# Reordering the last expert's pieces around expert 30's down products in a float32 mixture-of-experts kernel

### Which function is being tuned?

```python
def expert_block(args):
    xb, e = args                         # up to 128 rows of one expert
    gate = xb @ w_gate[e] + b_gate[e]    # 1024 x 1024
    up = xb @ w_up[e] + b_up[e]
    gate = jnp.minimum(gate, 7.0)
    up = jnp.clip(up, -7.0, 7.0)
    glu = gate * jax.nn.sigmoid(1.702 * gate)
    return (glu * (up + 1.0)) @ w_down[e] + b_down[e]
...
out = segment_sum(y_buf * gate_buf[:, None], tok_buf, ...)
```

### What was edited?

The order for the last expert becomes g0 to g5, d0, g6, g7, d1, d2, d3 (before: g0 to g5, d0, g6, d1, g7, d2, d3), where the d pieces are expert 30's. The fold of the up product stands behind d1, the turning of expert 31's activation behind d2; its result goes to `xh` instead of `hh`, which d3 of expert 30 still reads. The six products whose result nobody reads (`tensor_hold`) are gone. The bias products of the join move, and ScalarE's and VectorE's steps move with the order.

```diff
--- before.py
+++ after.py
@@ -340,7 +340,8 @@
             return [("g", p) for p in range(8)]
         if e == E:
             return [("d", p) for p in range(4)]
-        return [(a[0], int(a[1])) for a in "g0 g1 g2 g3 g4 g5 d0 g6 d1 g7 d2 d3".split()]
+        row = "g0 g1 g2 g3 g4 g5 d0 g6 d1 g7 d2 d3" if e + 1 < E else "g0 g1 g2 g3 g4 g5 d0 g6 g7 d1 d2 d3"
+        return [(a[0], int(a[1])) for a in row.split()]
 
     W1, W2 = w_in[0], w_in_2[0]
     n_v, n_u, n_q, n_k, n_o = (slot(W1, c0, 4) for c0 in (1024, 2056, 0, 512, 1536))
@@ -936,15 +937,17 @@
             P.wait_ge(s_ys, e)
             if e == 0:
                 P.wait_ge(s_spk, 1)
-        rows_by_columns(n_d[e, p], p, 4, hh, hl, 0 if p else t_mid[e] + 1, small(e)).then_inc(s_mm, 1)
+        rows_by_columns(n_d[e, p], p, 4, hh if e + 1 < E else xh, hl, 0 if p else t_mid[e] + 1, small(e)).then_inc(s_mm, 1)
         if p == 0 and small(e + 1):
             P.wait_ge(s_low, fold["gate", e + 1])
             tensor_fold(0, egl).then_inc(s_fold, 1)
         if p == 0 and e + 2 < E:
             tensor_turn_rows(e + 2)
-        if p == 3 and small(e + 1):
+        if p == (3 if e + 2 < E else 1) and small(e + 1):
             P.wait_ge(s_low, fold["up", e + 1])
             tensor_fold(2, eul).then_inc(s_fold, 1)
+        if p == 2 and e + 2 == E:
+            tensor_turn_mid(E - 1)
 
     def tensor_experts():
         P.wait_ge(s_tall, 16)
@@ -955,10 +958,6 @@
         for e in range(E + 1):
             if e == E:
                 tensor_down_bias(0)
-                tensor_hold(6, 3)
-                tensor_turn_mid(E - 1)
-                tensor_down_bias(1, (0,))
-                tensor_hold(3, 3)
             for what, p in items(e):
                 if what == "g":
                     tensor_gate_up(e, p)
@@ -973,12 +972,6 @@
         for hf in halves:
             mm(PS[:, 2 * j + hf, :], GtT[:, j], bd[:, 512 * hf:512 * hf + 512], True, True)
 
-    def tensor_hold(bank, times):
-        P.wait_ge(s_lo, n_d[E - 1, 0] + 1)
-        P.wait_ge(s_tl, t_rows[E - 1] + 1)
-        for _ in range(times):
-            mm(PS[:, bank, :], foldw, WH[buf[n_d[E - 1, 0]]][:, 0], True, True)
-
     def tensor_last(j, part, end):
         for hf in range(2):
             last = P.matmul(PS[:, 2 * j + hf, :], lastw[:, j], part[:, hf], start=False, stop=end, skip_group_check=True)
@@ -994,13 +987,14 @@
         unit(n_v2 + kh, kh, c, 2, by_token(h3, l3))
 
     def tensor_join():
-        tensor_down_bias(1, (1,))
+        tensor_down_bias(1, (0,))
         P.wait_ge(s_last, 3)
         P.wait_ge(s_ys, E)
         tensor_last(0, yh, False)
-        tensor_last(1, yh, False)
+        tensor_down_bias(1, (1,))
         P.wait_ge(s_last, 4)
         tensor_last(0, yl, True)
+        tensor_last(1, yh, False)
         tensor_last(1, yl, True)
         tensor_down_bias(2)
         tensor_last(2, yh, False)
@@ -1343,7 +1337,6 @@
         for e in range(E + 1):
             if e == E:
                 scalar_out(E - 2)
-                scalar_turn8(t_mid[E - 1], hh, E - 1)
             for what, p in items(e):
                 if (what, p) == ("g", 0) and small(e) and e >= 3:
                     scalar_out_low(e - 2)
@@ -1351,8 +1344,10 @@
                     scalar_gate_low(e)
                 if (what, p) == ("d", 1) and e + 1 < E:
                     scalar_rows(e + 1)
-                if (what, p) == ("d", 2) and small(e):
+                if (what, p) == ("d", 2 if e + 1 < E else 1) and small(e):
                     scalar_up_low(e)
+                if (e, what, p) == (E - 1, "d", 3):
+                    scalar_turn8(t_mid[E - 1], xh, E - 1)
                 high(ahead(n_g[e, p] if what == "g" else n_d[e - 1, p]))
                 if (what, p) == ("g", 2 if small(e) else 0) and e >= 2:
                     scalar_out(e - 2)
@@ -1900,14 +1895,15 @@
         vector_further_count()
         for e in range(E + 1):
             if e == E:
-                vector_turn8(t_mid[E - 1], hh, hl, E - 1)
                 vector_last()
             for what, p in items(e):
                 if (what, p) == (("d", 1) if e else ("g", 7)) and e + 1 < E:
                     vector_turn8(t_rows[e + 1], xs if small(e + 1) else xh, xl, e + 1)
-                if (e, what, p) == (E - 1, "d", 3):
+                if (e, what, p) == (E - 1, "d", 2):
                     vector_up(E - 1)
                     vector_glu(E - 1)
+                if (e, what, p) == (E - 1, "d", 3):
+                    vector_turn8(t_mid[E - 1], xh, hl, E - 1)
                 low(ahead(n_g[e, p] if what == "g" else n_d[e - 1, p]))
                 if (what, p) == ("g", 0) and e:
                     vector_up(e - 1)
```

### What does the profiler show before the change?

How to read it: one execution, slowest core, us unless ns; L and a number is a source line. 1 busy time by engine, 2 the same in 40 slices (tenths; PEclk the granted TensorE clock), 3 DMA queues, 4 the chain that set the end, 5 groups by cost and what they waited for, 6 DMA issues and landing times.

```text
span 1673.7 us, 19532 instructions
## 1 busy us (share of the span) xinstructions
PE 1609.6 (96%) x7495; PEld 1301.5 (78%) x7495; DVE 1351.4 (81%) x1059; ACT 1194.3 (71%) x932; POOL 239.6 (14%) x170
## 2 busy tenths in 40 slices
PE   8999979999999999999999999999999999999998
PEld 6877867777877877877877877877776887788886
DVE  4576689999999999999999999999997535864343
ACT  5354358888888888888898898898894366763232
POOL 2502037131121121121111111112010000000000
PEclk9999989999999999999999999999999999999999
DMA  8412379999999999999999999999994512114311
GB/s 295 136 51 76 124 278 334 406 404 415 414 406 417 411 409 415 408 413 408 410 416 403 411 412 406 410 412 399 403 395 134 188 64 76 51 57 176 101 63 51
DMA packets 97343, 487.86 MB, mean 291 GB/s; under 512 B 14645, under 2 KB 16365, under 8 KB 48096
## 3 DMA queue, kind: packets, MB, share of 16 engines
q1 hardware_dynamic: 82848, 463.69, 69.4%
q0 software_dynamic: 10480, 18.17, 4.2%
q10 hardware_dynamic: 3920, 4.72, 0.8%
HBM read 478.00 MB, written 25.08 MB: 301 GB/s over the span
## 4 chain that ended last, share of the span: by engine, by line
PE 76%; DVE 13%; ACT 6%; issue 3%; DMA 1%; DVEq 0%; ACTq 0%
PE PS L574 68%; ACT WH L1129 5%; DVE WL L1503 4%; DVE low L1503 4%; PE PS L835 3%; PE PS L1050 1%; DVE eu L1865 1%; DVE eu L1870 1%; PE PS L849 1%; PE PS L606 1%; DVE hl L1856 1%; DMA h2d<-HV 1%; PE PS L1064 1%; PE PS L705 0%; PE PS L1043 0%
## 5 line engine op out<-in xcount | busy, mean ns | idle before, releaser
L1129 ACT ACTIVATE WH<-land 128x2048 fp32r<-128x2048 f32 x210 | 396.5, 1912 | 134.6 <-PE PS L574 134.0
L1129 ACT ACTIVATE WH<-ring 128x2048 fp32r<-128x2048 f32 x216 | 407.7, 1912 | 87.3 <-PE PS L574 82.9
L1503 DVE TENSOR_TENSOR low<-ring,WH 128x2048 fp32r<-128x2048 f32 x194 | 437.1, 2287 | 19.5 <-ACT WH L1129 18.6
L1503 DVE TENSOR_TENSOR WL<-land,WH 128x2048 fp32r<-128x2048 f32 x190 | 427.5, 2287 | 20.4 <-ACT WH L1129 19.6
L2223 POOL DMA_INDIRECT accd<-ys,lists x28 | 60.2, 2149 | 742.6 <-ACT ys L1337 734.0
L574 PE MATMUL PS<-WH,xh 128*128 128x512 f32 x512 | 161.0, 396 | 4.1 <-DVE low L1503 1.9
L574 PE MATMUL PS<-WH,hh 128*128 128x512 f32 x512 | 147.4, 389 | 0.0
L574 PE MATMUL PS<-WH,xs 128*128 128x512 f32 x512 | 144.4, 405 | 1.8 <-DVE xs L1854 1.8
L574 PE MATMUL PS<-WH,xl 128*128 128x512 f32 x512 | 137.2, 390 | 0.0
L574 PEld LDWEIGHTS PS<-WH,xs 128*128 128x128 f32 x512 | 98.1, 195 | 22.0 <-issue 2.2
L574 PE MATMUL PS<-h,WH 128*128 128x512 f32 x288 | 113.4, 394 | 0.0
(11 more groups left out here) (443 smaller groups left out, 2975.8 us busy)
## 6 DMA issues: line engine op xcount, KB each, us to landing
land<-in_w_up_dram SPq DMA_DIRECT2D x71, 1024.0 KB, 9.8
ring<-in_w_down_dram SPq DMA_DIRECT2D x71, 1024.0 KB, 10.6
ring<-in_w_gate_dram SPq DMA_DIRECT2D x66, 1024.0 KB, 10.7
land<-in_w_gate_dram SPq DMA_DIRECT2D x62, 1024.0 KB, 11.2
ring<-in_w_up_dram SPq DMA_DIRECT2D x57, 1024.0 KB, 10.2
land<-in_w_down_dram SPq DMA_DIRECT2D x57, 1024.0 KB, 10.8
ring<-in_w_in_dram SPq DMA_DIRECT2D x19, 1024.0 KB, 13.0
land<-in_w_in_dram SPq DMA_DIRECT2D x13, 1024.0 KB, 5.4
```

The source lines that it names most:

```text
L1129: A.activation(WH[buf[n]], lands[spot[n]], ACT.Copy).then_inc(s_hi, 1)
L1503: V.tensor_tensor(WLn[n], lands[spot[n]], WH[buf[n]].bitcast(F32), SUB).then_inc(s_lo, 1)
```

### How fast was the old version?

| | |
|---|---|
| median of 3 runs | 1674.03 us (1672.72 to 1676.4) |
| profiled execution, its own time | 1675.01 us |
| its span | 1673.7 us |
| granted TensorE clock, mean | 0.986 |
| TensorE busy | 1609.6 us (96%) |
| VectorE busy | 1351.4 us (81%) |
| ScalarE busy | 1194.3 us (71%) |

### What did the forecast say?

Only TensorE's gap between expert 30's last down products (1254.44 us) and expert 31's first (1260.50) was at stake; up and glu 1.5 us earlier, then 5.25 us instead of 3.07, gave 0.7 us later: 1674.7 us, range 1671.8 to 1678.6.

### What happened to the run time?

Change in run time: +0.23%.

| | before | changed |
|---|---|---|
| median of 20 runs | 1674.89 us (1672.26 to 1676.69) | 1678.28 us (1673.81 to 1685.48) |
| ratio to before | | 1.0023, 95% interval 1.0014 to 1.0032 |
| runs above 1680 us | 0 of 20 | 7 of 20 |
| profiled execution | 1675.01 us, span 1673.7 | 1675.33 us, span 1674.0 |

The changed kernel is 0.23% slower, about 3.9 us, and its times are spread wider. The profiled execution is one of its shortest (only 0.3 us over the one of before), so its span alone does not show the loss.

The account below looks back on a forecast made before the run.

Parts of the forecast that it names:

- 0.7 was forecast: Expert 31's first down product: begins at about 1261.2 us instead of 1260.50, 0.7 us later than before.
- the wait: TensorE after d2, near 1252.6 us: idles about 3.3 us until VectorE's up and glu end near 1255.9.
- The step that failed: TensorE's new idle stretch: 1674.7 us counts no clock loss there; chance 0.72 for within 0.2%.
- the strongest way to be clearly slower: Idle stretch lowers TensorE's clock to 1.2 GHz over about 7 us, costing 3.5 us more: 1678.3 us; slower by over 0.2%: 0.18.
- the 2.9 of the sum: Expert 30's piece d3, behind the turning: twelve products 0.227 us apart, 2.9 us.
- The removed idle products stood in waits and free nothing by themselves: TensorE's idle products: removing them gives back no time by itself.
- The handover was sized at 1.25 us: Between d3 and expert 31's first down product: ScalarE's output copy of expert 30 with its handover, 1.25 us.
- 5.25 were forecast: From glu's end to the first down product: turning 1.1, d3 2.9, output copy with handover 1.25; 5.25 us, before 3.07.
- The reordered join products lie in waits and cost nothing: Join behind the last expert: its reordered products stand in waits and cost nothing.

Follow-up runs that it names:

- the fourth execution of the changed kernel: Changed kernel profiled again with only a wait on a constant in the untaken overflow branch; 1678.71 us, span 1677.4 us.
- the second: Changed kernel measured again with only a wait on a constant in the untaken overflow branch; its profiled execution took 1674.48 us, span 1673.2 us.

### Why was the prediction wrong?

The prediction forecast 1674.7 us and no change by over 0.2%. The measured 1678.28 us lies near the upper end of its range, but the kernel became slower by 0.23%, beyond what the runs leave uncertain. In every profile of the changed kernel the last expert's first down product begins at 1262.3 to 1263.0 us instead of 1260.50; counted from ScalarE's copy of the same expert's gate product (its first write of `eg`), which comes ahead of the pieces that change places, that is 2.4 to 2.6 us late, where 0.7 was forecast.

- **The main cause.** VectorE subtracts the second down piece of expert 31 ahead of the two instructions that make expert 31's activation (`vector_up` and `vector_glu`, up and glu for short). So TensorE waits 3.0 us in front of the turning (the transposition of that activation) and the granted clock falls to 0.50 behind the wait; and behind the turning now stand expert 30's last down piece (d3) and four bias products. With up and glu put one piece earlier on VectorE, and nothing else, the wait was 0.31 us, the first down product began at 1258.05 us, and the kernel took 1672.79 us, 5.1 us less than the changed kernel beside it (1677.9) and 0.11% less than before. The prediction had the wait rightly: it had glu ending near 1255.9 us, and the trace has 1255.14, in an execution that ran 0.5 us ahead of the one before up to there.
- **The step that failed** was that the clock would not fall in the likeliest case; the prediction kept that for "the strongest way to be clearly slower", at 1678.3 us and with a chance of 0.18. All five profiles of the changed kernel have the clock at 0.50 for about 3.4 us right after the wait. Piece d3 took 4.6 us instead of the 2.9 of the sum in the profile of 1675.33 us. With eleven idle products in the wait the clock stayed at 1.00 and d3 ended 1.6 us earlier behind the turning. The Trainium skill (TensorE: Matmul & The Clock Gate, HAM oscillation — how this bites in real kernels) works out the penalty of a low stretch as its length times one half. By that, as an estimate, 3.4 us cost 1.7 us, and the 1.4 to 1.6 us measured on this path are close to it. Not every low stretch has this price: up to that gate copy the profile of the changed kernel has 40.9 us at the low clock and the one of before 34.1, and the changed one was 0.5 us ahead there.
- **That the measured median meets the 1678.3 us of this rival is luck.** It was made up of 7 us at the low clock in one place on top of a first down product 0.7 us late (the terms give 1678.2). The runs had 3.4 us of it behind the wait, a start that was late by other terms too, and a join in which it differs from execution to execution.
- **"The removed idle products stood in waits and free nothing by themselves"** was true and missed what they did. Taken out of the kernel before, with no other change, they made it slower, 1678.11 us (ratio 1.0014, 1.0004 to 1.0024), and its profile has the clock at 0.50 from 1258 to 1264.6 us, where before it was 1.00. They are not needed where the wait is short: the kernel with up and glu earlier has none of them either.
- **The handover was sized at 1.25 us and took 1.84.** The prediction had only expert 30's 1.11 us output copy and its handover between d3 and the first down product. But TensorE does not start when that copy ends (1261.96 us): it starts 0.63 us later, after its own four bias products, which the sum put at nothing. Together with the clock, turning to first down product took 7.2 to 7.4 us where 5.25 were forecast; with the clock at 1.00 it took 5.83. From the start of the bias products (1260.68) to the next product (1262.59) it is 1.91 us, and in the kernel before, where the output copy was no part of the wait behind them, it was 1.91 us as well:

```profile
1254.82 1.98 PE L574 MATMUL PS<-bd,GtT 32*128 32x512 f32 x4
...
1256.73 0.96 PE L574 MATMUL PS<-WH,foldw 128*128 128x512 f32 x3
```

- **"The reordered join products lie in waits and cost nothing"** was wrong by 0.45 us. From expert 31's output copy to the first sum it took 3.31 us in the old order and 3.76 in the new. Putting the old order back brought nothing in all (1678.16 us), since its bias half then delayed the down products by 1.0 us.
- **The later spread was not foreseen.** Over 35 runs of the changed kernel against 67 of before, the means lie 4.2 us apart, and span times one less the mean granted clock, an upper bound of what the clock costs, is 2.8 us higher (uncertain by 1.9). The profiled executions of 1674.48 and 1678.71 us are the same program, with 0 and 10.2 us at 1.2 GHz in the join. What is not settled: eleven of 35 executions took above 1680 us, and no profile caught one. Their mean clock is 0.978 to 0.983, against 0.983 to 0.988 in the others, which is enough for their excess of 8 to 10 us in ten of them, but where in the kernel the clock was low in them, and what made it fall, was not shown. Idle products in the wait left 2 of 12 such times, the old join order 1 of 11, and both together 1 of 12. With up and glu earlier none of 12 took above 1675.54 us.

### What carries over to other kernels?

When work is moved in front of a dependent step on one engine, look at what stands ahead of that step on the other in-order engines too: here moving two VectorE instructions past one subtraction was worth more than the whole reorder. Products without use that fill a gap are not waste to be tidied away; before removing them, ask what the granted clock was with them, and count a clock loss as the likely case where a wait such as the 3.0 us here opens. When times of one program spread, look at the mean granted clock of each run beside its span, but ask where the clock was low before calling it the cost: in a stretch in which the engine waits anyway it costs nothing. And in a handover count what the waiting engine itself has queued in front, here the four bias products, and not only the copy that it waits for.

### What did the runs show of the hardware?

- The granted clock fell to 0.50 after a wait of 3.0 us in every profile of the changed kernel (five), but also after a stretch in which TensorE was busy 2.30 of 3 us, partly with bias products of 32 rows (the kernel before without its idle products). Products without use kept it at 1.00 in the first case. Low stretches lasted about 3.4, 6.8 or 10.2 us.
- The same program had 0, 3.4, 6.8 or 10.2 us of low clock in the same join. At 1.2 GHz products of 512 columns began 0.43 us apart, and at 2.4 GHz 0.226 us (in the changed kernel eight of them take from 1265.49 to 1267.30 us). The Trainium skill (TensorE: Matmul & The Clock Gate, Wait — 56ns, not 53.3ns?) has 426.7 and 215.7 ns; the first agrees, the second is about 10 ns less than measured here with fp32r operands.
- The eleven profiles had 34.1 to 41.0 us at the low clock up to 1244 us and reached expert 31's gate copy between 1243.31 and 1244.37 us, in no clear order by low time (1243.31 and 1244.11 with 34.1 us, 1243.61 and 1244.37 with 40.9 and 41.0 us). From there on it counted: the fourth execution of the changed kernel, with 10.2 us in the join, is 4.2 us longer than the second, with none.
